# Mixer copies and state decay moved to ScalarE, a warm-up of TensorE, and several waits moved, in a two-layer hybrid decoder step

### Which function is being tuned?

```python
# mixers: one input projection, three head groups, one output projection
h = rms_norm(x, norm_mix) @ w_in            # 18 column tiles of 128
o_mla = attend(q, latent cache)             # 8 heads; prompt causal, samples over 16 pages of 128
o_ssd: h = h * exp(cs_end) + B^T (wend * x)  # 4 heads, state 64x128, conv width 4, chunks of 128
       y = ((C B^T) * decay * dt) x + exp(cs) * (C h)
o_gla: S = S * exp(b_last) + (k * exp(b_last - b))^T v   # 4 heads, 32x64, chunks of 64
       o = mask(q~ k~^T) v + q~ S
x = x + concat(o_mla, rms_norm(o_ssd), rms_norm(o_gla) * silu(g)) @ w_o
x = x + memory_attention(rms_norm(x))       # 4 heads, 256 memory tokens
x = x + (silu(conv3(xn @ w_u)) * (xn @ w_v)) @ w_down     # width 2816
```

### Which lines change?

- ScalarE makes the samples' spread tokens (`own_samples`, 4 copies with a mask column as scale, in two buffers `bm` and `vm` of half the width) and decays the sample states (16 copies); GpSimd's three wide products for this are gone.
- TensorE's GLA state product forms only the diagonal blocks, so VectorE updates the state in one instruction per chunk, in two alternating buffers. The samples' SSD state products, and VectorE's additions and SSD output, go between or behind the GLA chunks. Both `yi` products come ahead of the `y` products.
- Before its first projection TensorE does 18 matmuls of 128x128 on a zeroed tile whose result nobody reads. x is loaded in four parts, the first weights after the first of them.
- Odd tiles of x are scaled by ScalarE, even ones by GpSimd.
- `query_blocks` is moved behind `new_scores` on TensorE and ScalarE; `cache_max` (a transpose) is moved one page later, the first `hidden_sums` into the last four turns of the up loop.

```diff
@@ -507,7 +511,7 @@
                 pe.wait_ge(*banks.before(kind, l, i))
                 for k in range(KD):
                     if norm is not None:
-                        pe.wait_ge(on["scaled"].sem, norm * KD + k + 1)
+                        pe.wait_ge(on["scaled_odd" if k % 2 else "scaled"].sem, norm * KD // 2 + k // 2 + 1)
                     last = mm(out[:, 0:T], w[:, k, :], xg[:, k, :], start=(k == 0), stop=(k == KD - 1))
                 last.then_inc(banks.full(kind, l, i), 1)
...
-                ssd_states(l, 0)
...
+                for g in range(2):
...
+            def ssd_states(l, g, half):
...
-                    pe.wait_ge(*banks.emptied("a", l, i))
                     b = banks.open("score", "dS", l, c)
                     pe.wait_ge(*banks.before("dS", l, c))
-                    mm(b[:, 0:256], kwz[:, c, :], tok[:, i, 512:768], **F).then_inc(banks.full("dS", l, c), 1)
...
+                    for h in range(4):
+                        last = mm(b[32 * h:32 * h + 32, 0:64], kwz[:, c, 32 * h:32 * h + 32],
+                                  tok[:, i, 512 + h * 64:576 + h * 64], **F)
+                    last.then_inc(banks.full("dS", l, c), 1)
                     if c:
+                        ssd_states(l, (c - 1) // 2, (c - 1) % 2)
                         pe.wait_ge(*banks.emptied("dS", l, c - 1))
+                    pe.wait_ge(*banks.emptied("a", l, i))
...
-                        last = mm(b[64 * hh:64 * hh + 64, 0:P], gst, qtm[:, hh::2, c * 64:(c + 1) * 64],
+                        last = mm(b[64 * hh:64 * hh + 64, 0:P], gst[(c - 1) % 2], qtm[:, hh::2, c * 64:(c + 1) * 64],
...
+                    if g == 2 and j == 0 and s:
+                        cache_max(l, s - 1)
...
-                    if t % 4 == 1 and 0 <= t // 4 - 1 < NB:
-                        cache_max(l, t // 4 - 1)
+                    if t == NB * GROUPS + 1:
+                        cache_max(l, NB - 1)
...
+            pe.wait_ge(*on["c_pad"].at(0))
+            for _ in range(18):
+                mm(banks.t[7][:, 0:P], c_tok_t[:, 2 * P:3 * P], c_tok_t[:, 2 * P:3 * P], **F)
...
-                        query_blocks(l)
                         key_norms(l)
                 memory_keys(l, 0)
                 new_scores(l)
+                query_blocks(l)
                 prompt_attention(l)
                 tokens_first(l)
                 gla_decay(l)
                 ssd(l)
                 gla_inputs(l)
-                ssd_states(l, 1)
                 ssd_norm(l)
                 gla(l)
...
-                states(0)
                 gla_masks(l)
-                states(1)
+
+            def ssd_out(l):
...
+            def states(l, g, half):
+                dve.wait_ge(*on["h_scaled"].at(l))
+                b = banks.of("hs", l, g, half)
+                dve.wait_ge(*banks.filled("hs", l, g, half))
+                o = hnat[:, g, 4 * half:4 * half + 4, :]
+                TTO(o, o, b[:, :].rearrange("p (b n) -> p b n", b=4), ALU.add).then_inc(V.free("hs", l, g, half), 1)
+
...
@@ -1490,24 +1508,26 @@
                 for c in range(4):
                     b = banks.of("dS", l, c)
                     dve.wait_ge(*banks.filled("dS", l, c))
-                    if c:
-                        dve.wait_ge(*banks.filled("o", l, c))
-                    for h in range(4):
-                        rows = slice(32 * h, 32 * h + 32)
-                        blk = b[rows, h * 64:(h + 1) * 64]
-                        ins = dve.tensor_copy(gst[rows, :], blk) if c == 0 else \
-                            STT(gst[rows, :], gst[rows, :], ge[rows, 64 * c + 63:64 * c + 64], blk, ALU.mult, ALU.add)
-                        if h < 3:
-                            ins.then_inc(V.step(), 1)
-                        else:
-                            ins.then_inc(V.free("dS", l, c), 1)
+                    new = gst[c % 2]
+                    if c == 0:
+                        dve.tensor_copy(new, b[:, 0:64]).then_inc(V.free("dS", l, c), 1)
+                    else:
+                        if c >= 2:
+                            dve.wait_ge(*banks.filled("o", l, c - 1))
+                        STT(new, gst[(c - 1) % 2], ge[:, 64 * c + 63:64 * c + 64], b[:, 0:64], ALU.mult,
+                            ALU.add).then_inc(V.free("dS", l, c), 1)
+                        states(l, (c - 1) // 2, (c - 1) % 2)
                     dve.wait_ge(*V.last)
+                ssd_out(l)
                 dve.wait_ge(gsb_in, 16 * (l + 1))
                 TTO(gso, gsb, ge[:, TP + NQ - 1:T:NQ].unsqueeze(2).broadcast_to([P, NB, 64]), ALU.mult).then_inc(V.step(), 1)
                 dve.wait_ge(*V.last)
-                b = banks.of("dSs", l)
-                dve.wait_ge(*banks.filled("dSs", l))
-                TTO(gso, gso, b[:, :].rearrange("p (b v) -> p b v", b=NB), ALU.add).then_inc(V.free("dSs", l), 1)
+                for half in range(2):
+                    b = banks.of("dSs", l, half)
+                    dve.wait_ge(*banks.filled("dSs", l, half))
+                    o = gso[:, 4 * half:4 * half + 4, :]
+                    TTO(o, o, b[:, 0:256].rearrange("p (b v) -> p b v", b=4), ALU.add).then_inc(V.free("dSs", l, half), 1)
+                states(l, 1, 1)
                 dve.wait_ge(*on["o_rs"].at(l))
                 for g in range(2):
                     STT(mix[:, 6 + g, :], osb[:, g, :], pc(l, "g_gla", g), qtm[:, g, :], ALU.mult, ALU.mult).then_inc(V.step(), 1)
...
-                hidden_sums(l, 0)
+                    if j >= NFF - 4:
+                        hidden_sums(l, 0, (j - NFF + 4,))
...
-                    act.wait_ge(x_in[m // 4], 16)
+                    act.wait_ge(x_in[m // 2], 16)
+                if m % 2:
+                    copy(xg[:, m, :], x[:, m, :], scale=pc(n // 3, NORMS[n % 3], m)).then_inc(A.fire(on["scaled_odd"]), 1)
...
+            def own_samples(l, out, at, signal):
+
+                act.wait_ge(*A.last)
+                for b in range(4):
+                    ins = copy(out[0:TS, b, :], tok[0:TS, 2, at:at + 256], scale=cc("bmask4", TS)[:, b:b + 1])
+                    ins.then_inc(A.step() if b < 3 else A.fire(on[signal]), 1)
+
...
+                own_samples(l, vm, 512, "vm_ready")
...
+                own_samples(l, bm, 256, "bm_ready")
+                act.wait_ge(hnat_in, 16 * (l + 1))
+                for g in range(2):
+                    for b in range(NB):
+                        at = TP + NQ * b + NQ - 1
+                        ins = copy(hnat[:, g, b, :], hnat[:, g, b, :], scale=ecs[:, g, at:at + 1])
+                        ins.then_inc(A.step() if (g, b) != (1, NB - 1) else A.fire(on["h_scaled"]), 1)
                 gla_keys(l)
...
+                for m in range(0, KD, 2):
...
-                mask = cc("bmask", TS)
-                pool.wait_ge(*banks.emptied("tok", l, 3))
-                TTO(bm[0:TS, :, :], spread(tok[0:TS, 2, 256:512], 1, NB), spread(mask, 2, 256), ALU.mult).then_inc(G.fire(on["bm_ready"]), 1)
-                pool.wait_ge(*G.last)
-                pool.wait_ge(*banks.emptied("cp", l, 1))
-                pool.wait_ge(hnat_in, 16 * (l + 1))
-                for g in range(2):
-                    ins = TTO(hnat[:, g, :, :], hnat[:, g, :, :], spread(ecs[:, g, TP + NQ - 1:T:NQ], 2, P), ALU.mult)
-                    ins.then_inc(G.step(), 1) if g == 0 else ins.then_inc(G.fire(on["h_scaled"]), 1)
-                pool.wait_ge(*G.last)
                 pool.wait_ge(*banks.emptied("h2", l))
                 store(io["hp_out"][l], hfin_t)
-                pool.wait_ge(*banks.emptied("hs", l, 1, 1))
-                store(io["hs_out"][l], hnat_t)
-                pool.wait_ge(*banks.emptied("tok", l, 5))
-                TTO(bm[0:TS, :, :], spread(tok[0:TS, 2, 512:768], 1, NB), spread(mask, 2, 256), ALU.mult).then_inc(G.fire(on["vm_ready"]), 1)
-                pool.wait_ge(*G.last)
                 for t in range(KR_GROUPS):
...
-            sp.dma_start(x[:, 0:4, :], io["x"][:, 0:4 * T]).then_inc(x_in[0], 16)
-            sp.dma_start(x[:, 4:KD, :], io["x"][:, 4 * T:]).then_inc(x_in[1], 16)
+            sp.dma_start(x[:, 0:2, :], io["x"][:, 0:2 * T]).then_inc(x_in[0], 16)
             limit[:] = [1]
             fill(("win",))
             limit.clear()
+            for i in range(1, 4):
+                sp.dma_start(x[:, 2 * i:2 * i + 2, :], io["x"][:, 2 * i * T:2 * (i + 1) * T]).then_inc(x_in[i], 16)
```

More of the change, by code:

```diff
@@ L57 @@
 KR_GROUPS = 4
+NORMS = ("g_mix", "g_mem", "g_ffn")
 PGROUPS, KEPT = 12, 4
@@ L66 @@
           ("causal", 384), ("cos", T), ("sin", T), ("hmask", 4), ("bmask", NB), ("pmask", 4),
-          ("invn", 1), ("eps", 1), ("fold", 64), ("row32", 1)]
+          ("invn", 1), ("eps", 1), ("fold", 64), ("row32", 1), ("bmask4", 4)]
 def columns(table):
@@ L251, in trunk @@
         c_tok = c_tok_t[:, 0:3 * P].rearrange("p (i c) -> p i c", i=3)
+        krs_t = kept_t[:, 2112:2112 + HEADS * TP]
         c_new = c_tok_t[:, 2 * P:3 * P + 1]
@@ L260, in tiny @@
```

(76 more changed lines are left out.)

1 line of the change is left out of this document (removed).

### What did one profiled run look like?

How to read it: one execution, slowest core, us unless ns; L and a number is a source line. 1 busy time by engine, 2 the same in 40 slices (tenths; PEclk the granted TensorE clock), 3 DMA queues, 4 the chain that set the end, 5 groups by cost and what they waited for, 6 DMA issues and landing times.

```text
span 1466.5 us, 23065 instructions
## 1 busy us (share of the span) xinstructions
PE 1384.1 (94%) x8048; PEld 1133.0 (77%) x8048; DVE 913.7 (62%) x1870; ACT 565.8 (39%) x1529; POOL 254.7 (17%) x362
## 2 busy tenths in 40 slices
PE   7998879999998999999999897899999989999999
PEld 5665647777786899999976566577777768999999
DVE  1344657888613788787523556688884257778864
ACT  1145617676504333330012364376673142333200
POOL 2010222111021322220100102321110222222200
PEclk9999969999989999999999998899999899999999
DMA  7330514444134344444443305254440353444342
GB/s 254 116 114 15 194 45 135 117 120 110 28 101 165 127 145 132 135 132 137 143 144 118 102 1 196 78 134 116 111 113 1 129 178 116 145 144 139 119 136 95
DMA packets 79428, 175.21 MB, mean 119 GB/s; under 512 B 11761, under 2 KB 46098, under 8 KB 78418
## 3 DMA queue, kind: packets, MB, share of 16 engines
q1 hardware_dynamic: 75664, 164.11, 35.0%
q0 software_dynamic: 3360, 9.18, 2.1%
q10 hardware_dynamic: 290, 0.45, 0.1%
HBM read 167.41 MB, written 6.29 MB: 118 GB/s over the span
## 4 chain that ended last, share of the span: by engine, by line
PE 57%; DVE 28%; ACT 9%; issue 4%; DMA 1%; SPq 1%; DVEq 0%
PE pair L511 12%; PE pair L1134 8%; DVE area L1653 7%; PE pair L862 6%; PE pair L863 6%; PE pair L975 5%; ACT area L1849 4%; PE bank L1134 3%; PE bank L896 2%; DVE small L1543 2%; DVE area L1671 2%; DVE area L1677 1%; PE pair L952 1%; DVE area L1669 1%; ACT area L1855 1%
## 5 line engine op out<-in xcount | busy, mean ns | idle before, releaser
L511 PE MATMUL pair<-xg,slot 128*128 128x320 f32 x768 | 214.6, 438 | 9.7 <-DMA slot<-in_weights 9.7
L511 PEld LDWEIGHTS pair<-xg,slot 128*128 128x128 f32 x768 | 146.8, 192 | 72.7 <-DMA slot<-in_weights 9.7
L1522 DVE TENSOR_REDUCE small<-sq 128x8 f32<-128x512 f32 x256 | 168.1, 681 | 53.7 <-ACT sq L2070 52.5
L2070 ACT ACTIVATE sq<-pair 128x512 f32<-128x512 f32 x256 | 152.3, 595 | 5.5 <-DVE small L1522 5.5
L1653 DVE TENSOR_TENSOR area<-slot 128x512 f32<-128x512 f32 (+1 forms) x128 | 85.2, 667 | 43.5 <-PE pair L1134 43.4
L1103 PE MATMUL pair<-sq,area 128*128 128x160 f32 x736 | 111.1, 300 | 0.0
L862 PE MATMUL pair<-wkq,area 128*128 128x288 f32 x320 | 107.4, 417 | 0.0
L1849 ACT ACTIVATE area<-area 128x336 f32<-128x336 f32 (+4 forms) x112 | 63.4, 567 | 112.0 <-DVE area L1671 78.8
L863 PE MATMUL pair<-wkq,area 128*128 128x288 f32 x320 | 103.8, 406 | 0.0
L1103 PEld LDWEIGHTS pair<-sq,area 128*128 128x128 f32 x736 | 103.2, 190 | 0.7 <-DVE area L1653 0.2
L2266 POOL TENSOR_SCALAR xg<-x,par 128x320 f32<-128x320 f32 x48 | 58.4, 1224 | 253.2 <-DVE x L1603 174.7
(11 more groups left out here) (455 smaller groups left out, 2765.7 us busy)
## 6 DMA issues: line engine op xcount, KB each, us to landing
slot<-in_weights SPq DMA_DIRECT2D x216, 512.0 KB, 3.4
area<-in_cache SPq DMA_DIRECT2D x160, 130.0 KB, 2.1
kept<-in_cache SPq DMA_DIRECT2D x96, 130.0 KB, 2.2
slot<-in_weights SPq DMA_DIRECT2D x18, 384.0 KB, 3.2
xg<-in_ssd_t SPq DMA_DIRECT2D x2, 1024.0 KB, 4.8
area<-in_ssd_n SPq DMA_DIRECT2D x2, 1024.0 KB, 13.4
hs_out<-area POOLq DMA_DIRECT2D x2, 1024.0 KB, 4.1
x<-in_x SPq DMA_DIRECT2D x2, 640.0 KB, 6.5
```

What stands on the lines that cost most here:

```text
L511: last = mm(out[:, 0:T], w[:, k, :], xg[:, k, :], start=(k == 0), stop=(k == KD - 1))
L1522: dve.tensor_reduce(ssk[:, t % 2, 8 * j:8 * j + 8], ksq[k % 3], AX.X, ALU.add).then_inc(V.fire(on["k_summed"]), 1)
L2070: f(ksq[k % 3].rearrange("p (a h) d -> p a h d", a=2), b4[:, :, :, NQ - at:NQ - at + 64], ACT.Square).then_inc(A.fire(on["key_free"]), 1)
```

### How fast was the old version?

| | us |
|---|---|
| median of 3 runs (lowest, highest) | 1465.49 (1463.94, 1467.71) |
| profiled execution's own time | 1468.3 |
| its span | 1466.5 |
| TensorE busy | 1384.1 (94%) |
| VectorE busy | 913.7 (62%) |
| ScalarE busy | 565.8 (39%) |
| GpSimd busy | 254.7 (17%) |
| mean granted TensorE clock | 0.969 of full |

### What happened to the run time?

Run time went down by 3.1%.

| | before | after |
|---|---|---|
| median, us (lowest, highest) | 1464.72 (1463.11, 1467.71) | 1419.81 (1416.62, 1423.75) |
| ratio (95% interval) | | 0.9692 (0.9663, 0.9722) |
| span of the profiled execution | 1466.5 | 1421.9 |
| mean granted TensorE clock | 0.969 | 0.975 |

A forecast was written before the change was run, and what follows sets the result against it. TensorE was taken to bound most of the kernel, but to wait in the mixers behind VectorE and ScalarE chains. Terms summed to 41 us, some 26 in the mixers, cut to 33: 1432 us, range 1413 to 1450.

The forecast's parts named there:

- Query blocks: Query blocks moved behind the key norms, with odd tiles scaled by ScalarE: 3 us together.
- Wide products moved from GpSimd to ScalarE: Mixers: GpSimd's wide products take shared time from VectorE; with them on ScalarE, 6 us a layer back.
- the 1.5 us that I had let reach the path: Mixers: ScalarE pays about 7 us of copies, of which 1.5 us were let reach the path.
- The first GLA state's wait: Mixers: decayed state's first step no longer behind the SSD output; nearly all of 9.5 us in two layers.
- 2 us a layer for the chunks: Mixers: later GLA chunks no longer take four narrow instructions each; 2 us a layer.
- A clock held longer by a denser array: Mixers: a denser array should hold its clock longer; 2 us a layer.
- Cache maxima and hidden sums: Outside the mixers: later cache maximum removes most of 8.0 us, early hidden sums most of 5.4; 10 us counted.
- The start: Kernel start: 9.7 us of waiting for weights becomes warm-up and earlier landing, but constants land late; 2 us.
- Odd tiles by ScalarE: Odd tiles scaled by ScalarE, priced with the query blocks behind the key norms: 3 us together.
- The cut from 41 to 33 us for overlaps: Whole kernel: new waits and overlaps eat some, so the sum of 41 us was cut to 33.
- Mixers 17.9 us where I had 26: Mixers, both layers: the terms there together were to give some 26 us.
- The other side: State copies ahead of ScalarE's SSD and GLA work lengthen its chain beyond VectorE's gain: 1472 us; slower 0.02.

### Why was the prediction right in its direction and range, and wrong in most of its terms?

I said 1432 us, 1413 to 1450, faster. It is 1419.81 against 1464.72 us. The main cause is that TensorE no longer stands behind VectorE and ScalarE at fixed places. Most of it is the order of the work: of the 44.6 us by which the profiled execution is shorter, 15.2 are the later query blocks, 12.7 the GLA chunks, about 5 the later GLA key products with both yi products ahead, and 6.7 the page loop. The move of GpSimd's products to ScalarE shows no gain. The largest single part is one to which I had given at most 3 us.

- **Query blocks, priced at 3 us together with the odd tiles: this step failed most.** The move alone in the kernel before shortened the stretch from the query latents to the mixers by 7.5 / 7.6 us, as much as in the changed kernel (7.5 / 7.7). The time fell from 1469.62 to 1453.48 us, 16.1 us, of which a few microseconds up and down are the clock elsewhere. TensorE had waited 4.1 us a layer for VectorE's rotation of the queries, which the key norms did not need, had then run the block product at a granted clock of 0.57 of full, and ScalarE's key factors stood behind 2.4 us of block copies. The 8.2 us line of TensorE's waits was in the profile of before, third from the top; I did not tie it to the moved function.
- **Wide products moved from GpSimd to ScalarE, priced at 6 us a layer: wrong.** With them back on GpSimd, the spread products at half width, the changed kernel took 1417.66 us (ratio 0.963 where the changed kernel has 0.9692), no slower. VectorE was stretched as I read it (a 0.69 us addition took 2.43 us), but only some 2 us a layer of that were on the path, and ScalarE's copies, put ahead of the token copies, made TensorE wait 1.6 us a layer in return, close to the 1.5 us that I had let reach the path. I had read the change as one of engine only; it halves the width too. At half width GpSimd's product takes 1.89 us instead of 3.60, and the small subtraction beside it 0.46 us instead of 2.16, so part of what I meant to gain comes with the width on either engine. No run has before's full width in the changed kernel, so this part stays open.
- **The first GLA state's wait, 9.5 us nearly all counted, and 2 us a layer for the chunks: roughly right in size, but not two independent terms.** From the GLA transposes to the norm the stretch fell from 23.9 / 21.8 to 16.5 / 16.5 us, 12.7 us in both layers, where I had 13.5. The old chain alone, put back, changed nothing (10.3 / 10.4 us from first GLA product to norm, against 10.4 / 10.4); the old places alone, with the products on GpSimd, made 18.7 / 18.5; both together 22.1 / 23.1. With state products of 1.1 us between the chunks the slow updates cost nothing, and with fast updates the old places cost 2 us a layer instead of 6. The 9.5 us also overlap with the 6 us a layer of the item above: the copy that ends this wait stood right behind the two products of the SSD output, so what stretched them stretched the wait. Beside a half-width product of GpSimd they took 2.00 us instead of 3.76, and the wait was 2.99 us instead of 4.75.
- **Not in my sum: the GLA key products behind the products with G, and both yi products ahead of the y products.** These two moves alone in the kernel before shortened the stretch from the product of the gates to the GLA transposes from 24.2 / 24.2 to 21.6 / 21.8 us. TensorE's wait ahead of the y products, 6.2 us in two layers, stood in the waits of before.
- **A clock held longer by a denser array, 2 us a layer: not seen.** The granted clock of the mixers was 0.79 and is 0.75. It may even be lower for ScalarE's copies at the token transposes: TensorE waits 1.6 us at 158 to 160 us and then runs the six microseconds from 162 at 0.50, where without those copies it runs them at 1.00.
- **Cache maxima and hidden sums, 10 us: right in sum (9.2), not in parts.** The page loop is 3.5 / 3.2 us shorter, and 4.1 / 3.6 us longer again with the maximum back in its place. The hidden sums' wait fell by 5.0 us, but the MLP only by 1.0 / 1.5 us.
- **The start, 2 us: right.** The first norm product comes at 12.4 us instead of 17.1, and the six projections behind it take 2.2 us more, waiting for weights that now come behind x. No run took the warm-up away, so its own share stays open.
- **Odd tiles by ScalarE: nothing seen.** The stretches with a norm in them, from the last page product to the MLP, are 115.0 us before and 115.1 / 115.0 after; it was not tried alone.
- **The cut from 41 to 33 us for overlaps: wrong.** 44.6 us came in the trace. Mixers 17.9 us where I had 26, the query order 15.2 where I had at most 3; the errors are of opposite sign, and that the range held is in good part luck.
- **The other side, the state copies lengthening ScalarE's chain, to 1472 us: it did not come.** The figure had no sum behind it. The 16 state copies took 4.77 us and ended at 180.5 us, 1.96 us before ScalarE's next input was there. The wait that did appear, 3.2 us in two layers, is for the four spread copies ahead of the token copies.

On the stretched instructions the Trainium skill, "SBUF — State Buffer", section "Who interferes with whom", says that a VectorE instruction with two inputs in SBUF contends with a GpSimd instruction that reads SBUF, and that one with at most one such input does not, outside its two-port modes. The trace agrees: the addition with both inputs in SBUF took 2.43 us beside GpSimd's product, the one that reads PSUM 0.68 us. ScalarE, by the same page, never waits on anyone; by that, moving the products should only help. The runs at half width show no gain from it, as what they displaced on ScalarE was itself on the path.

### What carries over to other kernels?

When a diff moves a function, look up that function's own line in the waits of the engine that bounds the kernel. Where that engine stands, in program order, behind something that the next work does not need, moving it can give back the whole wait and the slow matmuls behind it (here 4.1 us of waiting, 7.6 us of time). Moving work to a free engine pays only if what it delays there is off the path: put it behind whatever frees the bounding engine's banks. When a change moves work and also makes it smaller, try each alone. Two remedies for one wait are not two gains, so price them together, and test them by putting both back.

### What did the runs show that I had not expected?

A short wait may have cost several times its length. In the changed kernel with VectorE's SSD output ahead of the chunks, TensorE waited 0.76 us more, and the stretch from the first GLA product to the norm grew by 3.8 / 3.6 us: the granted clock was 0.52 in the six microseconds from 192 us, where it was 0.78. That the short wait brought the clock down is likely, as both layers show it, but it is one profiled execution and not shown otherwise.

The clock also differs for the same instructions between executions and layers. The output projection's first tiles follow the samples' last, thin products. Windows of the changed kernel (layer 1) and of the kernel with the places of before (layer 0) there:

```profile
1097.00:1103.00 6.00, 6.00 (x26) 5.64 (x26) 1.38 (x3) 1.30 (x3) 0.32 (x1) 0.50 0.42 145
```

```profile
388.00:394.00 6.00, 6.00 (x57) 6.00 (x55) 0.97 (x2) 1.78 (x4) 1.09 (x1) 1.00 0.61 178
```

Where these microseconds run at 0.50, that is 1.2 GHz, the stretch from the output projection to the memory attention takes 42.7 us, where they run at 1.00, 2.4 GHz, 36.1 us. Both layers had the slow form before (42.5 / 42.6) and after (42.7 / 42.7), so it explains none of the gain, but each of the nine other kernels tried has the fast form in one layer or both. This 6.6 us step is larger than several effects tried here, and is why stretches, not times, decided them. The Trainium skill, "TensorE: Matmul & The Clock Gate", section "What's actually happening", says that the gate's schedule does not start with the kernel and that its phase makes the change of level vary from run to run; these runs agree in that the same instructions met both levels. What would hold the clock there was not tried.
